# TensorE's delta rule steps written as loops, and twelve half experts copied to bf16 in DRAM instead of ten

### Which function is being tuned?

```python
D_MODEL, SEQ, N_DELTA_HEADS, DELTA_HEAD_DIM, CHUNK = 1024, 2048, 4, 128, 64
N_EXPERTS, EC_CAPACITY, EXPERT_FF = 16, 2, 2048

def _chunk_gated_delta_rule(q, k, v, g, beta):
    out_dtype = v.dtype
    q, k, v, g, beta = (a.astype(jnp.float32) for a in (q, k, v, g, beta))
    B, H, T, Dk = q.shape
    Dv = v.shape[-1]
    N = T // CHUNK
    q = q.reshape(B, H, N, CHUNK, Dk)
    k = k.reshape(B, H, N, CHUNK, Dk)
    v = v.reshape(B, H, N, CHUNK, Dv)
    beta = beta.reshape(B, H, N, CHUNK)
    g = jnp.cumsum(g.reshape(B, H, N, CHUNK), axis=-1)
    incl = jnp.tril(jnp.ones((CHUNK, CHUNK), dtype=bool))
    strict = jnp.tril(jnp.ones((CHUNK, CHUNK), dtype=bool), -1)
    diff = g[..., :, None] - g[..., None, :]
    decay = jnp.where(incl, jnp.exp(jnp.where(incl, diff, 0.0)), 0.0)
    kk = jnp.einsum('bhncd,bhnsd->bhncs', k, k)
    a_mat = jnp.where(strict, beta[..., :, None] * kk * decay, 0.0) + jnp.eye(CHUNK, dtype=jnp.float32)
    rhs = jnp.concatenate([v * beta[..., None], k * (beta * jnp.exp(g))[..., None]], axis=-1)
    sol = lax.linalg.triangular_solve(a_mat, rhs, left_side=True, lower=True, unit_diagonal=True)
    u, w = sol[..., :Dv], sol[..., Dv:]
    qk = jnp.where(incl, jnp.einsum('bhncd,bhnsd->bhncs', q, k) * decay, 0.0)
    q_dec = q * jnp.exp(g)[..., None]
    g_last = g[..., -1]
    k_dec = k * jnp.exp(g_last[..., None] - g)[..., None]
    def step(S, xs):
        q_c, k_c, u_c, w_c, qk_c, gl_c = xs
        v_new = u_c - jnp.einsum('bhcd,bhde->bhce', w_c, S)
        o_c = jnp.einsum('bhcd,bhde->bhce', q_c, S) + jnp.einsum('bhcs,bhse->bhce', qk_c, v_new)
        S = S * jnp.exp(gl_c)[..., None, None] + jnp.einsum('bhcd,bhce->bhde', k_c, v_new)
        return S, o_c
    xs = tuple(jnp.moveaxis(a, 2, 0) for a in (q_dec, k_dec, u, w, qk, g_last))
    _, o = lax.scan(step, jnp.zeros((B, H, Dk, Dv), jnp.float32), xs)
    return jnp.moveaxis(o, 0, 2).reshape(B, H, T, Dv).astype(out_dtype)

def _hybrid_mixer(xn, w_in, conv_w, a_log_fwd, dt_bias_fwd, a_log_bwd, dt_bias_bwd,
                  head_norm_w, pool_w, pool_scale, w_out):
    B, T, _ = xn.shape
    H, Dh = N_DELTA_HEADS, DELTA_HEAD_DIM
    proj = jnp.einsum('btd,dc->btc', xn, w_in)
...
    o_fwd = _chunk_gated_delta_rule(q, k, v, g_f, beta_f)
    rev = lambda a: jnp.flip(a, axis=2)
    o_bwd = rev(_chunk_gated_delta_rule(rev(q), rev(k), rev(v), rev(g_b), rev(beta_b)))
    o = jnp.swapaxes(o_fwd + o_bwd, 1, 2)
    o = _rmsnorm(o, head_norm_w) * jax.nn.silu(z.reshape(B, T, H, Dh))
    o_delta = o.reshape(B, T, DELTA_WIDTH)
...
    return jnp.einsum('btc,cd->btd', jnp.concatenate([o_delta, o_pool], axis=-1), w_out)

def _expert_choice_ffn(xn, router_w, w_gate, w_up, w_down):
    B, T, D = xn.shape
    cap = EC_CAPACITY * T // N_EXPERTS
    probs = jax.nn.softmax(jnp.einsum('btd,de->bte', xn, router_w).astype(jnp.float32), axis=-1)
    gate, idx = lax.top_k(jnp.swapaxes(probs, 1, 2), cap)
    bidx = jnp.arange(B)[:, None, None]
    xg = xn[bidx, idx]
    h = jax.nn.silu(jnp.einsum('becd,edf->becf', xg, w_gate)) * jnp.einsum('becd,edf->becf', xg, w_up)
    y = jnp.einsum('becf,efd->becd', h, w_down) * gate[..., None].astype(xn.dtype)
    return jnp.zeros_like(xn).at[bidx, idx].add(y)

def reference(x, norm_mix_w, w_in, conv_w, a_log_fwd, dt_bias_fwd, a_log_bwd, dt_bias_bwd,
              head_norm_w, pool_w, pool_scale, w_out, norm_ffn_w, router_w,
              expert_w_gate, expert_w_up, expert_w_down, norm_final_w):
    h = x
    for i in range(DEPTH):
        h = h + _hybrid_mixer(_rmsnorm(h, norm_mix_w[i]), w_in[i], conv_w[i],
                              a_log_fwd[i], dt_bias_fwd[i], a_log_bwd[i], dt_bias_bwd[i],
                              head_norm_w[i], pool_w[i], pool_scale[i], w_out[i])
        h = h + _expert_choice_ffn(_rmsnorm(h, norm_ffn_w[i]), router_w[i],
                                   expert_w_gate[i], expert_w_up[i], expert_w_down[i])
    return _rmsnorm(h, norm_final_w)
```

### Which lines change?

1. TensorE's delta rule steps: step 0 and step 15 stay written out, steps 1 to 9 become the body of one loop and steps 10 to 14 that of another (with the transposes of finished heads). Addresses that depend on the chunk are computed in registers; the tiles are seen as bytes for that. Semaphores that TensorE waits on in the loop no longer count up over the steps: TensorE waits for a small constant and takes it off again (take), and many producers increment once for a group of four instructions. Some waits move to other engines or fall away, since in TensorE's order another wait covers them.
2. In a step, K·K and K·Q of a head now stand next to each other, pe_dv comes after the fourth power sum, and pe_head after the fifth. ScalarE copies the last power before the exponentials of the next chunk. The last update of the state, which nothing reads, is left out.
3. PRE has twelve units instead of ten, and seven of the copies are issued in delta rule steps 1, 3, 5, 7, 9, 11 and 13, where before there were five, in steps 3, 5, 8, 10 and 13.

```diff
...
             e.wait_ge(S["cc_pool"], 10)
+
             for d_ in range(2):
-                pe_dv(e, d_, 0)
-            for t in range(NTC + 1):
...
+                e.sem_inc(S["ds_b%d" % d_], 1)
+            for d_ in range(2):
+                pe_dv(e, d_)
+            pe_step(e, chunk_bytes(0), first=True, head=False, last=False)
+            with e.Fori(1, 10) as t:
+                pe_step(e, chunk_regs(e, t), first=False, head=False, last=False)
+            with e.Fori(10, NTC - 1) as t:
+                pe_step(e, chunk_regs(e, t), first=False, head=True, last=False)
+            pe_step(e, chunk_bytes(NTC - 1), first=False, head=True, last=True)
+            tail = chunk_bytes(NTC)
+            for d_ in range(2):
+                take(e, "du_rv%d" % d_, 6)
+                pe_s1(e, d_, tail)
+            for d_ in range(2):
+                pe_s2(e, d_, tail)
+            for d_ in range(2):
+                take(e, "ds_vn%d" % d_, 1)
+                pe_o2(e, d_, tail)
+            for p in (6, 7):
+                for i in range(2):
+                    e.wait_ge(S["do_acc%d" % i], NTC)
+                    if p == 7:
+                        e.wait_ge(S["on_cp"], 14)
+                    pe_head(e, i)
+
+        def take(e, name, n):
+
+            e.wait_ge(S[name], n).then_inc(S[name], -n)
+
+        class At:
+            pass
+
+        def chunk_bytes(t):
+
+
+            a = At()
+            a.at = [chunk_of(t, d_) * 256 for d_ in range(2)]
+            a.before = [chunk_of(t - 1, d_) * 256 for d_ in range(2)]
+            a.vals = [chunk_of(t - 1, d_) * 1024 for d_ in range(2)]
+            a.qkt = ((t - 1) % 2) * 1024
+            a.in_regs = False
+            return a
+
+        def chunk_regs(e, t):
+
+            a = At()
+            a.at = [e.snap(t * 256), e.snap((NTC - 1) * 256 - t * 256)]
+            a.before = [e.snap(a.at[0] - 256), e.snap(a.at[1] + 256)]
+            a.vals = [e.snap(a.before[0] * 4), e.snap(a.before[1] * 4)]
+            a.qkt = e.snap((t - 1) % 2 * 1024)
+            a.in_regs = True
+            return a
+
+        def cols(flat, start):
+
+            return flat[:, bass.ds(start, 256)].bitcast(BF16)
+
+        MOVING, STATIONARY = 0, 1
+
+        def done_with(e, a, op, k):
+
+            if a.in_regs:
+                e.free_register(bass.RegisterHandle(op.ins.ins[k].regref, e.engine))
+
+        def pe_step(e, a, first, head, last):
+
+            for d_ in range(2):
+                pe_kq(e, d_, a, first)
+            if not first:
+                for d_ in range(2):
+                    pe_s1(e, d_, a)
+            for c in CX:
+
+                take(e, "du_ak" + c.d, 1)
                 for h in range(4):
-                    op = e.transpose(pb16(c.b3)[:, h * 128:(h + 1) * 128], OGB[i][:, h * 128:(h + 1) * 128], identb[:, :])
-                op.then_inc(S["on_tr"], 1)
-
-        def pe_dv(e, d_, t):
+                    op = e.transpose(v4(c.b1)[:, h, :], c.AK[:, h, :], ident[:, :])
+                op.then_inc(S["du_pm" + c.d], 1)
+            for c in CX:
+                pe_square(e, c)
+            if not first:
+                for d_ in range(2):
+                    pe_s2(e, d_, a)
+            for c in CX:
+                pe_power_sum(e, c, 1)
+            if not first:
+                for d_ in range(2):
+                    pe_ds(e, d_)
+            for c in CX:
+                pe_power_sum(e, c, 2)
+            if not first:
+                for d_ in range(2):
+                    pe_o2(e, d_, a)
+            for c in CX:
+                pe_power_sum(e, c, 3)
+            for c in CX:
+                pe_power_sum(e, c, 4)
+            if not last:
+                for d_ in range(2):
+                    pe_dv(e, d_)
+            for c in CX:
+                pe_power_sum(e, c, 5)
+            if head:
+
+                for i in range(2):
+                    pe_head(e, i)
+            for c in CX:
+
+                e.wait_ge(S["du_rv" + c.d], 5)
+                g0 = c.og.start
+                for h in range(4):
+                    e.matmul(vP(c.b1)[c.og, h, 0, :], c.ATK[c.ig, h, g0:g0 + 64], c.PR[0][c.ig, h, 1, :], start=True, stop=True)
+                    op = e.matmul(vR(c.b0)[c.og, h, :], c.PR[0][c.og, h, 1, :], ident[c.og, g0:g0 + 64], start=True, stop=True)
+                op.then_inc(S["du_pm" + c.d], 1)
+            for c in CX:
+                e.wait_ge(S["du_pt" + c.d], 8)
+                for h in range(4):
+                    op = e.matmul(vR(c.b0)[c.og, h, :], c.PT[0][c.og, h, :], c.PR[1][c.og, h, 0, :], start=True, stop=True)
+                op.then_inc(S["du_pm" + c.d], 1)
+
+        def pe_head(e, i):
+
+            c = CX[i]
+            take(e, "on_g", 1)
+            for h in range(4):
+                op = e.transpose(pb16(c.b3)[:, h * 128:(h + 1) * 128], OGB[i][:, h * 128:(h + 1) * 128], identb[:, :])
+            op.then_inc(S["on_tr"], 1)
+
+        def pe_dv(e, d_):
+
             c = CX[d_]
-            e.wait_ge(S["du_ug" + c.d], t + 1)
-            if t >= 2:
-
-                e.wait_ge(S["ds_s" + c.d], t - 1)
+            take(e, "du_ug" + c.d, 1)
             e.matmul(v4(c.b2), c.sl[:, :], c.UG[:, :, :], start=True, stop=False)
             e.matmul(v4(c.b2), identb[:, :], c.neg, start=False, stop=True).then_inc(S["du_dv" + c.d], 1)
 
-        def pe_kq(e, d_, t):
+        def pe_kq(e, d_, a, first):
             c = CX[d_]
-            n = chunk_of(t, d_)
-            ns = slice(n * 128, (n + 1) * 128)
-            if t > 0:
-                e.wait_ge(S["du_rv" + c.d], 6 * t)
-                e.wait_ge(S["du_pt" + c.d], 10 * t - 2)
+            if not first:
+                take(e, "du_rv" + c.d, 6)
+                e.wait_ge(S["du_pt" + c.d], 8)
             for h in range(4):
-                op = e.matmul(v4(c.b1)[:, h, :], KT[:, h, ns], KT[:, h, ns], start=True, stop=True)
+                k_h = cols(KTB, a.at[d_] + h * 2 * T)
+                op = e.matmul(v4(c.b1)[:, h, :], k_h, k_h, start=True, stop=True)
+                if h == 3:
+                    op.then_inc(S["du_kq" + c.d], 1)
+                done_with(e, a, op, MOVING)
+                op = e.matmul(v4(c.b0)[:, h, :], k_h, cols(QTB, a.at[d_] + h * 2 * T), start=True, stop=True)
+                done_with(e, a, op, MOVING)
+                done_with(e, a, op, STATIONARY)
             op.then_inc(S["du_kq" + c.d], 1)
-            for h in range(4):
-                op = e.matmul(v4(c.b0)[:, h, :], KT[:, h, ns], QT[:, h, ns], start=True, stop=True)
-            op.then_inc(S["du_kq" + c.d], 1)
-
-        def pe_square(e, c, t):
-
-            e.wait_ge(S["du_pt" + c.d], 10 * t + 1)
+
+        def pe_square(e, c):
+
+            e.wait_ge(S["du_pt" + c.d], 1)
             for h in range(4):
                 for sl_ in BLK:
                     p, pt = c.AK[sl_, h, sl_], c.ATK[sl_, h, sl_]
@@ -571,14 +635,13 @@
                     op = e.matmul(vP(c.b1)[sl_, h, 1, :], p, pt, start=True, stop=True)
             op.then_inc(S["du_pm" + c.d], 1)
 
-        def pe_power_sum(e, c, t, j):
-
-            e.wait_ge(S["du_pt" + c.d], 10 * t + 1 + j)
+        def pe_power_sum(e, c, j):
+
+            e.wait_ge(S["du_pt" + c.d], 1 + j)
             if j == 1:
-                e.wait_ge(S["du_r1" + c.d], 2 * t + 2)
-                e.wait_ge(S["du_ak" + c.d], 5 * t + 5)
+                take(e, "du_r1" + c.d, 2)
             else:
-                e.wait_ge(S["du_rv" + c.d], 6 * t + j - 1)
+                e.wait_ge(S["du_rv" + c.d], j - 1)
             pr, pt = c.PR[j % 2], c.PT[j % 2]
             k0 = 0 if j < 4 else 1
             for h in range(4):
@@ -592,59 +655,48 @@
                     op = e.matmul(vR(c.b0)[sl_, h, :], pr[sl_, h, 0, :], pt[sl_, h, :], start=True, stop=True)
             op.then_inc(S["du_pm" + c.d], 1)
 
-        def pe_s1(e, d_, u):
+        def pe_s1(e, d_, a):
+
             c = CX[d_]
-            n = chunk_of(u, d_)
-            e.wait_ge(S["du_pt" + c.d], 10 * u + 10)
-            e.wait_ge(S["du_rv" + c.d], 6 * u + 6)
-            if u + 1 < NTC:
-                e.wait_ge(S["du_em" + c.d], u + 2)
-            else:
-                e.wait_ge(S["ds_s" + c.d], u)
-            if u > 0:
-                e.wait_ge(S["do_acc" + c.d], 5 * u)
-            e.wait_ge(S["ds_ek" + c.d], 2 * u + 1)
-            if u >= 10:
-                e.wait_ge(S["on_cp"], 2 * (u - 10) + 2)
+            take(e, "du_pt" + c.d, 10)
+            e.wait_ge(S["ds_ek" + c.d], 1)
             for h in range(4):
                 e.matmul(v4(c.b3)[:, h, :], c.EK[:, h, :], c.NTB[:, h, :], start=True, stop=True)
             for h in range(4):
-                op = e.matmul(v4(c.b2)[:, h, :], c.NTB[:, h, :], VTOK[:, n, h, :], start=True, stop=True)
+                op = e.matmul(v4(c.b2)[:, h, :], c.NTB[:, h, :], cols(VTB, a.vals[d_] + h * 256), start=True, stop=True)
+                done_with(e, a, op, MOVING)
```

(96 more changed lines are left out.)

87 lines of the change are left out of this document (8 added, 79 removed).

### What does the profiler show before the change?

One profiled execution on the slowest core, in us unless ns is written; L12 is line 12 of the kernel. 1 busy time (PEld: TensorE's weight loads), 2 busy tenths in 40 slices (PEclk: granted clock), 3 DMA queues, 4 the chain that ended last, 5 costly groups with the idle time before them and its releaser, 6 DMA issues.

```text
span 2215.7 us, 40457 instructions; the slowest of 8 cores (2186.8 to 2215.7 us)
## 1 busy us (share of the span) xinstructions
PE 1545.8 (70%) x15254; PEld 1118.7 (50%) x15377; DVE 867.6 (39%) x1839; ACT 644.4 (29%) x1291; POOL 432.8 (20%) x408
## 2 busy tenths in 40 slices
PE   1666777978878875874398767575857757758762
PEld 1322435866767764553276545454545545545541
DVE  2699674755556656345422102110211202211015
ACT  4567652433433443232121101010101101111105
POOL 1144004433333442011011101010111101111000
PEclk9978898989999987886599888788878978877776
DMA  8989997087486475977579999999999999999988
GB/s 200 118 100 120 112 112 90 3 92 82 60 88 87 59 86 120 210 233 147 111 182 168 229 169 228 177 223 178 217 190 212 224 177 218 230 177 220 175 157 325
DMA packets 90381, 349.38 MB, mean 158 GB/s; under 512 B 6224, under 2 KB 13264, under 8 KB 82512
## 3 DMA queue, kind: packets, MB, share of 16 engines
q0 software_dynamic: 73056, 297.97, 80.2%
q1 hardware_dynamic: 17136, 48.81, 6.4%
HBM read 517.85 MB, written 100.66 MB: 279 GB/s over the span
## 4 chain that ended last, share of the span: by engine, by line
PE 53%; another core or an unknown queue 15%; DVE 9%; issue 9%; ACT 6%; DMA 5%; SPq 1%; POOL 1%; DVEq 0%; ACTq 0%; POOLq 0%
PE ps L757 19%; PE ps L737 10%; PE ps L586 5%; DVE arena L1116 3%; PE ps L592 3%; PE ps L368 2%; DMA h_rows<-arena 2%; PE ps L547 2%; DMA h_rows<-arena,idx 1%; PE ps L659 1%; PE ps L422 1%; PE ps L668 1%; PE ps L724 1%; DMA arena<-h_rows 1%
## 5 line engine op out<-in xcount | busy, mean ns | idle before, releaser
L757 PE MATMUL ps<-arena 128*128 128x256 bf16 x4096 | 557.7, 297 | 266.1 <-DVE arena L1412 171.4
L757 PEld LDWEIGHTS ps<-arena 128*128 128x128 bf16 x4096 | 430.6, 106 | 395.6 <-issue 290.0
L1412 DVE TENSOR_TENSOR arena<-arena,ps 128x256 bf16<-128x256 f32 x256 | 107.5, 420 | 633.5 <-ACT arena L1036 633.5
L737 PE MATMUL ps<-arena 128*128 128x512 bf16 x929 | 252.7, 395 | 44.0 <-DMA arena<-wdn 32.4
L1036 ACT ACTIVATE arena<-ps 128x256 f32<-128x256 f32 x256 | 96.4, 383 | 596.5 <-PE ps L757 596.5
L586 PE MATMUL ps<-arena 64*64 64x128 f32 (+1 forms) x2560 | 160.9, 265 | 25.3 <-issue 18.5
L368 PE MATMUL ps<-arena 128*128 128x512 bf16 x498 | 136.2, 430 | 59.2 <-ACT arena L811 34.5
L737 PEld LDWEIGHTS ps<-arena 128*128 128x128 bf16 x1024 | 103.1, 101 | 120.1 <-issue 57.0
L586 PEld LDWEIGHTS ps<-arena 64*64 64x64 f32 x2560 | 130.5, 142 | 43.1 <-issue 39.1
L1116 DVE SCALAR_TENSOR_TENSOR arena<-arena,cw 128x2048 f32<-128x2048 f32 x48 | 135.9, 2832 | 9.4 <-ACT arena L813 4.8
L1431 DVE TENSOR_SCALAR arena<-ps,gate 128x512 f32<-128x512 f32 x32 | 22.5, 746 | 271.9 <-DMA h_rows<-arena,idx 270.3
(11 more groups left out here) (244 smaller groups left out, 2230.6 us busy)
## 6 DMA issues: line engine op xcount, KB each, us to landing
arena<-wgu POOLq DMA_DIRECT2D x22, 4096.0 KB, 71.7
arena<-wdn POOLq DMA_DIRECT2D x22, 2048.0 KB, 76.8
pre_gu<-wgu POOLq DMA_DIRECT2D x10, 4096.0 KB, 43.6
arena<-pre_gu POOLq DMA_DIRECT2D x10, 4096.0 KB, 71.3
pre_dn<-wdn POOLq DMA_DIRECT2D x10, 2048.0 KB, 59.7
arena<-pre_dn POOLq DMA_DIRECT2D x10, 2048.0 KB, 70.6
arena<-x SPq DMA_DIRECT2D x32, 512.0 KB, 10.3
h_rows<-arena SPq DMA_DIRECT2D x16, 512.0 KB, 11.1
```

What stands on the lines that cost most here:

```text
L737: op = e.matmul(pf(jc * 2 + half), HTT[:, fc, jc * 128:(jc + 1) * 128], WDN[u % 3][:, fc % 8, half * 512:(half + 1) * 512], start=(fc == 0 ...
L757: op = e.matmul(pf(hb)[:, gu * 256:(gu + 1) * 256], WGU[u % 3][:, gu, dc, (fc % 8) * 128:(fc % 8 + 1) * 128], XG[e_ % 2][:, dc, :], start= ...
L1412: e.tensor_tensor(out=HTT[:, fc, :], in0=SGs[fc % 2][:, :], in1=pf(4 + fc % 2)[:, 256:512], op=ALU.mult).then_inc(S["e_ht"], 1)
```

### How fast was the old version?

| | us |
|---|---|
| median of three runs | 2237.95 (2233.12 to 2259.16) |
| the profiled execution, its time | 2217.36 |
| the profiled execution, span of the slowest core | 2215.7 |
| PE, PEld, DVE, ACT, POOL busy | 1545.8, 1118.7, 867.6, 644.4, 432.8 |
| PE busy, delta rule, 300 to 700 us | 321.6 of 400 |
| share of DMA engines busy, 300 to 500 and 560 to 700 us | 0.61, 0.59 |

### What was expected?

The weights' DMA was taken to bound the expert stage, with TensorE the busiest engine in the delta rule, partly waiting on late instructions. Savings of 38 + 20, about 58 us, gave 2180 us; range 2135 to 2235 us.

### Faster or slower?

Change in run time: -2.4%.

The changed kernel takes 2180.76 us (median of four runs, 2174.18 to 2189.93) against 2236.84 us before (four runs): ratio 0.9758, 95% interval 0.9728 to 0.9788. It is faster by 2.4%, about 54 us by the ratio (the medians differ by 56). Ratios leave out the executions in which the cores of one die were slowed, so they are not exactly the quotients of the medians.

A forecast was written before the change was run, and what follows sets the result against it.

The forecast's parts named there:

- 38 us saved in the expert stage: Expert stage: two more copies save up to 42 us; 38 taken, since TensorE then waits less but not never.
- 20 in the delta rule: Delta rule: net gain of about 20 us, from about 50 us of waits removed against 28 us of loop cost.
- Both mechanisms: Expert stage: fewer weight bytes read, 38 us; delta rule: looped body on the core removes late-instruction waits, about 50 us.
- the cost of the loops: Delta rule loops: register arithmetic and semaphore decrements, 2 us a step, 28 us in all.
- a cost by bytes read: Expert stage: a half expert takes about 35 us on average, 42 read as f32 and 21 when copied.
- Late instructions: Delta rule: TensorE's "issue" gaps of some 3 us, 59 us in all, are instructions arriving late while weight copies run.
- 50 saved: Delta rule: a loop body staying on the core removes most late-instruction gaps in fourteen of sixteen steps, about 50 us.
- The strongest way to the other side: Delta rule loops: body fetched anew at each jump back, register addresses hold up matmuls; 6 us a step, costing 84 us.
- Its sum for that case: Whole kernel, if the loop body is fetched anew: 2237.95 - 38 - 50 + 84 + 16, about 2250 us.

The follow-up runs named there:

- the two timed beside a single run of before: Changed kernel with constant addresses of step 5 in both loops, 2128.12 us; changed kernel written out with five copies, none in the delta rule, 2238.74 us.

### Why was the prediction right, and where it was off?

The forecast was 2180 us, from 38 us saved in the expert stage and 20 in the delta rule; measured were 2180.76 us. Both mechanisms were there; that the total came within 1 us is luck, since the cost of the loops was 15 us above the forecast and the profiled stages account for 38 us of the gain alone. The main cause is one of two parts that need each other: expert weights are read as bf16 twice more, in a stage bound by DMA, and TensorE no longer fetches instructions for most steps of the delta rule, so that the copies can run there without holding it up. With the two more copies alone the kernel took 2230.28 us (0.9% less than before), with the loops alone 2218.01 us (1.2% less), with both 2180.76 us (2.4% less). With the copies and everything of the change but the loops it took 2240.81 us, as before (ratio 0.9987, interval 0.9955 to 1.0019).

**The expert stage.** The forecast took it to be bound by the weights' DMA, with a cost by bytes read: 42 us for a half expert read as f32, 21 for a copied one. Kernels with the same copies differ by 12 to 14 us in this stage (1075.7 and 1088.2 with ten; 1034.8 to 1048.8 with twelve; 1181.6 and 1168.4 with five), so the means say more than a single pair: 1175.0, 1082.0 and 1043.8 us with five, ten and twelve copies. That is 19 us for each copy in both steps, and 38 us for two, as forecast. The one profile before and the one after give 32 (1075.7 to 1043.4). The DMA share stayed at 1.03 and what lands rose from 203 to 218 GB/s.

**Late instructions.** The forecast read TensorE's gaps of about 3 us, with no releaser in the profile, as instructions that arrive late while the weight copies run. That holds. Without copies in the delta rule the same 128 packets of instructions were fetched, those gaps fell from 59 to 7 us and the stage from 539.3 to 466.3 us. So the five copies cost the kernel before 73 us, 21 more than the gaps that went; where these 21 us arise wasn't found. In a looped step this doesn't come up: the instruction queue carried 80 packets instead of 128, the 48 missing ones are 0.79 MB for twelve passes (14 less the first of each loop), 66 KB each, about the 64 KB that a written-out step fetched (62 packets for some 16 steps). While the first loop repeated, from 410 to 650 us on core 0, no instruction packet came and no gap of this kind was longer than 0.5 us; the gaps of 1 to 4 us that are left stand up to 374 us, from 657 to 677 us, where the second loop is entered, and from 822 us on, in the written-out end. With fixed addresses in the loops the steps took 25.7 us beside the copies, as written-out steps did without any. The runs show that a fetch beside a copy comes late, not what holds it up.

The Trainium skill, "Runtime: NRT & Kernel Launch", section "Instruction fetch mechanics", states that TensorE holds 128 KiB of instructions, refilled in blocks of 16 KiB, and the packets of 16.4 KB and a body of 66 KB that isn't fetched again agree with it. The same section of the Trainium skill says that the cost of crossing a block is mostly hidden. Here that is true without copies (26 us a step) and not with them (31 to 37 us). It also says that a jump to a target outside the current window of two blocks forces a fetch, one reason why kernels prefer full unrolling. Here the jump back over a body of 66 KB, four blocks, brought no packet, and the looped kernel beats the written-out one by 2.3% (ratios 0.9758 and 0.9987), some 51 us; the measurement decides.

**What the loop costs.** The forecast put register arithmetic and semaphore decrements at 2 us a step, 28 us in all, by 33 ns for each of about 65 instructions. This is the term that was too small, by its price and not by its count. With fixed addresses the delta rule took 486.2 us instead of 529.5: the addresses in registers cost 43 us, 3.7 us for a step of the first loop (29.4 less 25.7). The trace of the changed kernel has 57 arithmetic instructions for these addresses in each looped step, so 54 ns for each over the stage and 65 in the first loop, and not 33, although the record of one is 32 ns long. They stand between the matmuls: the pairs of matmuls K·K and K·Q start every 0.31 us instead of 0.11, with about three of them to a pair, and from the first of these sixteen matmuls to the next kind it is 3.2 us (582.55 to 585.71 us) instead of 1.1 (559.75 to 560.88 us). That is 2.0 of the 3.7 us. The decrements show no cost: written out and without copies, the kernel with them and with the new order had a delta rule of 463.2 us, the one of before 466.3; alone they weren't tried.

Another part is TensorE's clock. Windows of one looped step, core 0, then of one with fixed addresses; the number after the five engines is the granted clock:

```profile
580.00:585.00 5.00, 3.63 (x40) 2.55 (x35) 1.80 (x6) 2.89 (x8) 3.67 (x5) 0.76 0.84 97
585.00:590.00 5.00, 4.99 (x50) 4.12 (x51) 4.08 (x11) 2.47 (x5) 1.04 (x1) 0.56 1.07 120
590.00:595.00 5.00, 4.72 (x111) 4.40 (x109) 1.98 (x3) 2.31 (x7) 0.00 (x0) 1.00 0.97 102
```

```profile
530.00:535.00 5.00, 4.04 (x87) 3.46 (x84) 1.82 (x5) 3.44 (x9) 4.10 (x4) 1.00 1.00 103
535.00:540.00 5.00, 4.37 (x92) 3.86 (x91) 4.82 (x14) 3.71 (x8) 1.04 (x1) 1.00 1.02 114
```

With registers TensorE issues few matmuls here (40 in 5 us, where 87 ran with fixed addresses at the same place in the step). In this step the granted clock is at the lower of its levels, 1.2 GHz, from 582.6 us, about the first of these matmuls, to 589.4 us, and then at 2.4 GHz again; in every later pass of the first loop it falls so for 3.4 or 6.8 us. The sixteen matmuls that follow, up to 587.47 us, take 1.76 us, and 0.94 with fixed addresses at the full clock, so this costs about 0.8 us here. Steps of the first loop with 3.4 us at the lower level took 29.3 us on average and those with 6.8 us 29.45 (42 steps on the six cores other than 4 and 5), so the clock is the smaller part. The rest, 0.9 us, wasn't located.

**The delta rule's sum.** Its net gain was put at 20 us, 50 saved less 28 for the loops, and is 10 in the profiles (539.3 to 529.5). With fixed addresses the saving stands alone: 53 us (539.3 to 486.2), so that term had its size, and the cost of 43 us in place of 28 is what the sum had wrong. The loops also let seven copies run at no more than the price of five. Written out, the same kernel with seven took 577.6 us, so there the loops save 48 us after the 43 us of register cost; the two further copies alone made the written-out stage of before 28 us longer.

**What stays open.** The stages account for 38 us (9.8 and 32.3, less about 4 that the rest grew by), the timed runs for 54. Such a difference stands between before and each other kernel: the timed change is lower than the change of the two stages by 20 us with the two copies alone (-19 us timed), 27 with the loops alone (-27), 14 with the steps written out (-3), 21 with five copies and none in the delta rule (+12), and 7 in each of the two timed beside a single run of before. For the change itself it is 12 us. What they all share is the one profile of before, whose execution, at 2217.36 us, was 19 us below the median of its timed runs; the spans of the other kernels timed more than once lie 2 us below to 10 us above their medians. So the stage times of before are likely some us short; with one profile of it this is argued and not shown. It bears on the 20 us: the timed runs with the loops alone give 27 us (17 to 37 by the interval), so that net gain isn't refuted.

The strongest way to the other side that the forecast named, a body fetched anew at each jump back, was not what happened: only the passage into the second loop costs something like it, about 6 us once (with fixed addresses a step of 33.9 us beside 28.1). Its sum for that case has 16 us more for which it gives no reason.

### What carries over to other kernels?

When TensorE shows gaps of some us with no releaser while DMA queues are full, and steps beside a transfer are longer than the others (here 34 us against 26), look at the instruction queue: a loop whose body stays on the core lets the transfers run without those gaps, and work for the DMA engines can then be moved there. Price the loop by the arithmetic instructions for its addresses, and by what they take between matmuls and not by the length of their records: 57 a step took back 3.7 us, the lower clock included, and 43 us in all. Whether fewer such addresses in a pass can do the same work wasn't tried. In a stage where the DMA share is 1, count the bytes read per unit and not what lands: a copied half expert lands the same bytes and cost 19 us less.

### What was not expected of the hardware?

- A matmul pair (K·K and K·Q) with addresses computed in registers starts every 0.31 us, against 0.11 us with constants. About three arithmetic instructions stand between two pairs, each 32 ns long by its record, and each delays the pairs by about 67 ns. The granted clock is at its lower level for 3.4 or 6.8 us in each later pass of the first loop, from 0 to 3 us after the first of these matmuls on.
- The same copies cost the written-out delta rule 73 us (five copies) to 114 us (seven, 577.6 against 463.2). The mean share of 0.6 of the DMA engines in the kernel before gave no sign of it, since it averages stretches of mostly 0.9 and more while a copy runs and of near 0 between; nor did the instruction packets, 128 with 0.4% of the DMA time.
- The step that enters the second loop takes 36.0 us on core 0 (and the one behind it 35.8) and 38.7 us on core 3, where the later ones take 31.3 to 31.7; with ten copies it is 37.5 us on core 0.
